# A two-layer hybrid decoder step: next-stage loads issued inside the stage before, and sample queries broadcast by row transfers

### What does this kernel compute?

```python
# layer 0: h = rms_norm(x); x = x + ab_mixer(h)      (stick-breaking heads, gated DeltaNet heads, w_out)
# layer 1: h = rms_norm(x); x = x + c_mixer(h)       (w_in_c projection, retention, w_out_c)
# every layer, after its mixer:
def mem_xattn(h, mk, mv, wq, wo):                    # h = rms_norm(x), 4 heads of 256, 256 memory tokens
    q = (h @ wq).reshape(b, t, XA_HEADS, XA_HEAD_DIM)
    s = jnp.einsum('bthd,bmhd->bhtm', q, mk) * (XA_HEAD_DIM ** -0.5)
    p = jax.nn.softmax(s, axis=-1)
    o = jnp.einsum('bhtm,bmhd->bthd', p, mv).reshape(b, t, XA_HEADS * XA_HEAD_DIM)
    return o @ wo                                    # x = x + this
# the prompt attends to keys and values made from mem_prompt; each sample token has its own cached mk, mv
```

### Which lines change?

Weight staging (`w_raw`), first input tiles (`in_raw`) and the semaphores of both now live for all stages, and `w_halves` / `w_words` are one space that `chain`, `cross_attend` and retention use in turn. A stage issues the next one's first two weight tiles, and where it can the first chunk of its inputs, the first head's query, key and value tiles and the first two cached pages, before it ends. In a `chain` the low part of the first weight tile is made by VectorE instead of GpSimd. The first 8 tiles of w_in_c move from `linear` into the `chain` of layer 0's cross attention, as a second pass. In `cross_attend` the 8 sample queries are transposed once into rows, stored to DRAM, and each row is read back onto all 128 partitions by a transfer of 512 KB; the dots read it from SBUF. The diff, cut to its core:

```diff
+    def early_weights(self, sp, first):
+        w, tile = first
+        for u in range(2):
+            sp.dma_start(self.raw[:, u, :], w[tile + u]).then_inc(self.raw_in[u], 16)
+    def early_inputs(self, sp, src, tile0):
+        for kt in range(KT):
+            sp.dma_start(self.y[:, kt, :], src[tile0 + kt, :, 0:CH]).then_inc(self.y_in[kt], 16)
+    def early_cross(self, xq, kv, kv0, mem_k, s0, layer):
+        def then(sp, t, mm_done, done, stored):
+            q, kk, vt, cached = cross_views(self)
+            if t == 1:
+                sp.wait_ge(mm_done, done - 1)
+                for dst, src in ((kk, kv[kv0:kv0 + 2]), (vt, kv[kv0 + 8:kv0 + 10])):
+                    sp.dma_start(dst[0], src.rearrange("t p n -> p t n")).then_inc(self.head0_in, 16)
+            if t == 3:
+                sp.wait_ge(mm_done, done - 2)
+                for u in range(2):
+                    sp.wait_ge(stored[u], 16 * 5)
+                sp.dma_start(q[0], xq[0:2, :, 0:T].rearrange("t p n -> p t n")).then_inc(self.head0_in, 16)
+            if t in (4, 5):
+                sp.wait_ge(mm_done, done - 1)
+                sp.dma_start(cached[t - 4], mem_k[s0 + t - 4].rearrange("(b p) n -> p b n", p=128)
+                             ).then_inc(self.cached_early[t - 4], 16)
...
+        def low(m):
+            return (lo_done, m) if m else (first_low, 1)
+        def split_low(eng, m):
+            eng.wait_ge(hi_done, m + 1)
+            return eng.tensor_tensor(w_lo[:, m % KT, :], raw[:, m % RAW, :], w_hi[:, m % KT, :].bitcast(f32), ALU.subtract)
...
-            weights(0)
-            inputs(0, 0)
-            weights(1)
-            for kt in range(1, KT):
-                inputs(0, kt)
+            if not ready:
+                for kt in range(KT):
+                    inputs(0, kt)
...
+                if next_weights and n == N - KT + 2:
+                    sp.wait_ge(*low(KT * len(passes) - 1))
+                    k.early_weights(sp, next_weights)
+                if then and N - KT < n <= N:
+                    then(sp, n - 1 - (N - KT), mm_done, n, stored)
...
-            for m in range(KT * len(passes)):
-                pool.wait_ge(hi_done, m + 1)
-                pool.tensor_tensor(w_lo[:, m % KT, :], raw[:, m % RAW, :], w_hi[:, m % KT, :].bitcast(f32),
-                                   ALU.subtract).then_inc(lo_done, 1)
+            for m in range(1, KT * len(passes)):
...
+            split_low(dve, 0).then_inc(first_low, 1)
...
+            k.early_weights(sp, next_weights)
...
-                sp.dma_start(cached[:, i % NKV], src.rearrange("(b p) n -> p b n", p=128)).then_inc(cached_in[i % NKV], 16)
+                sp.dma_start(cached[i % NKV], src.rearrange("(b p) n -> p b n", p=128)).then_inc(cached_in[i % NKV], 16)
+            def row(s):
+                if s >= NKV:
+                    sp.wait_ge(dot_done, s - NKV + 1)
+                sp.dma_start(q_all[:, s % NKV, :], row_dram[s:s + 1, :].broadcast_to((128, D))).then_inc(q_all_in[s % NKV], 16)
...
-            head(0)
             sp.dma_start(qs[:, :, :], xq[:, :, T:NT].rearrange("t p n -> p t n")).then_inc(q_in, 16)
-            cache(0)
-            cache(1)
             head(1)
             cache(2)
             cache(3)
+            sp.wait_ge(rows_copied, 1)
+            sp.dma_start(row_dram, q_rows[:, :, :].rearrange("s b n -> s (b n)")).then_inc(rows_stored, 16)
+            sp.wait_ge(rows_stored, 16)
+            for s in range(NKV):
+                row(s)
             for n in range(NBATCH):
                 if n >= 1:
                     store(n - 1)
+                for s in (2 * n + 2, 2 * n + 3):
+                    if NKV <= s < S:
+                        row(s)
                 if n % PER == 0 and 2 <= n // PER + 1 < XH:
                     head(n // PER + 1)
                 for j in range(2):
                     if NKV + 2 * n + j < 2 * S:
...
+            sp.wait_ge(stored[0], 16 * (NBATCH // 2))
+            k.early_inputs(sp, og, 0)
...
-                    pe.wait_ge(head_in[h % 2], 48 * (h // 2 + 1))
+                    pe.wait_ge(*((head_in[h % 2], 48 * (h // 2 + h % 2)) if h else (k.head0_in, 48 * (layer + 1))))
...
-            def rows(s):
-                if s == 0:
-                    pe.wait_ge(q_in, 16)
-                else:
-                    pe.wait_ge(dot_done, s)
+            def rows():
+                pe.wait_ge(q_in, 16)
                 for f in range(KT):
-                    last = pe.matmul(ps[:, 6 + f // 4, f % 4 * 128:f % 4 * 128 + 128],
-                                     qs[:, f, s:s + 1].broadcast_to((128, 128)), k.c("ident"), start=True, stop=True)
+                    last = pe.transpose(ps[0:S, 6 + f // 4, f % 4 * 128:f % 4 * 128 + 128], qs[:, f, :], k.c("ident"))
                 last.then_inc(rows_done, 1)
...
-                if n < MID and j != 1:
-                    rows(2 * n + j // 2)
...
+            rows()
...
-                dve.wait_ge(cached_in[s % NKV], 16 * (s // NKV + 1))
-                dve.wait_ge(rows_done, s + 1)
+                dve.wait_ge(*page_in(s))
+                dve.wait_ge(q_all_in[s % NKV], 16 * (s // NKV + 1))
...
-                        last = dve.scalar_tensor_tensor(prod[:, m, f], cached[:, s % NKV, m, f], 1.0,
-                                                        ps[:, 6 + h // 2, XD * (h % 2):XD * (h % 2) + XD], ALU.mult,
+                        last = dve.scalar_tensor_tensor(prod[:, m, f], cached[s % NKV][:, m, f], 1.0,
+                                                        q_all[:, s % NKV, f], ALU.mult,
...
+            act.wait_ge(rows_done, 1)
+            act.copy(q_rows[:, :, :], ps[0:S, 6:8, :]).then_inc(rows_copied, 1)
...
+            if h == RH - 1:
+                k.early_inputs(sp, og, 0)
...
+        def attention_next(layer):
+            return {"next_weights": (ins["w_xo"], KT * layer),
+                    "then": k.early_cross(xq, outs["mem_kv_t"], 16 * layer, ins["mem_k"], S * layer, layer)}
+        def cross_attention(layer):
+            cross_attend(k, xq, outs["mem_kv_t"], 16 * layer, ins["mem_k"], ins["mem_v"], S * layer, og, layer, q_rows[layer])
+        def attended(layer):
+            return Pass(ins["w_xo"], KT * layer, load=(og, 0))
+        project_out(Pass(ins["w_oab"], 0, load=(og, 0)), queries(0), **attention_next(0))
         cross_attention(0)
         if upto < 6:
             return
-        with ExitStack() as stack:
-            tiles = rotary_tiles(k, stack)
-            a, b = halves(NT)
-            with a as hi, b as lo:
-                linear(k, ins["w_c"], 0, C_TILES, hi, lo, norm=(gains, G_MIX + KT),
-                       funcs=((C_PLAIN, AF.Copy), (C_TILES - C_PLAIN, AF.Silu)), out=cc,
-                       beside=lambda pool, stored: first_rotation(k, pool, stored, cc, ins["rope"], tiles))
-            retention(k, cc, og, gains, ins["ret_const"], ins["ret_state"], outs["ret_p"], outs["ret_s"], tiles)
+        tiles = rotary_tiles(k)
+        a, b = halves(NT)
+        with a as hi, b as lo:
+            chain(k, (attended(0), Pass(ins["w_c"], 0, norm=(gains, G_MIX + KT), out=cc)), hi, lo, ready=True,
+                  next_weights=(ins["w_c"], KT))
...
+            linear(k, ins["w_c"], KT, C_TILES - KT, hi, lo, ((C_PLAIN - KT, AF.Copy), (C_TILES - C_PLAIN, AF.Silu)),
+                   cc[KT:C_TILES], w_hi, w_lo, (ins["w_oc"], 0),
+                   lambda pool, stored: first_rotation(k, pool, stored, cc, ins["rope"], tiles))
+        retention(k, cc, og, gains, ins["ret_const"], ins["ret_state"], outs["ret_p"], outs["ret_s"], tiles)
         if upto < 7:
             return
-        project_out(Pass(ins["w_oc"], 0, load=(og, 0)), Pass(ins["w_oc"], KT, load=(og, KT)), queries(1))
-        cross_attention(1, final=(gains, G_FINAL, outs["y_t"]))
+        project_out(Pass(ins["w_oc"], 0, load=(og, 0)), Pass(ins["w_oc"], KT, load=(og, KT)), queries(1), ready=True,
+                    **attention_next(1))
+        cross_attention(1)
```

More of the change, by code:

```diff
@@ L177, in inverse_root_mean, with linear @@
     act.activation(r[:, :], r[:, :], k.AF.Exp, scale=-0.5).then_inc(r_done, 1)
-def linear(k, w, w0, n_tiles, hi, lo, load=None, norm=None, fresh=None, funcs=(), out=None, resid=None, sumsq=False,
-           beside=None):
+def linear(k, w, w0, n_tiles, hi, lo, funcs, out, w_hi, w_lo, next_weights, beside):
     k.recycle()
-    nc, ALU, AF, f32, f32r, ps = k.nc, k.ALU, k.AF, k.f32, k.f32r, k.ps
-    SLOTS = 4
-    SUM_BANK = 3
+    nc, ALU, AF, f32, ps = k.nc, k.ALU, k.AF, k.f32, k.ps
+    assert n_tiles % 2 == 0
@@ L192, in linear @@
     with ExitStack() as ctx:
[L193 to L220, removed]
+        def sem(name):
+            return [k.semaphore(k.name(f"{name}{u}")) for u in range(2)]
+        raw, loaded, seen = k.raw, k.raw_in, list(k.raw_n)
+        stage = ctx.enter_context(nc.sbuf_tensor(k.name("stage"), [128, 2, NT], f32))
```

(123 more changed lines are left out.)

166 lines of the change are left out of this document (35 added, 131 removed).

### Where does the old version spend its time?

The page is one execution under the profiler, slowest core; times in us unless marked ns, Lnnn a source line. Parts: engine busy times, 40 slices in busy tenths (PEclk is TensorE's granted clock), DMA queues, the critical chain, the costliest instruction groups (busy, mean ns, idle before and its releaser), DMA issues. The chain is left out here.

```text
span 3254.7 us, 46399 instructions
## 1 busy us (share of the span) xinstructions
PE 2872.8 (88%) x17599; PEld 2544.0 (78%) x17599; DVE 1533.7 (47%) x2189; ACT 905.5 (28%) x1567; POOL 638.4 (20%) x552
## 2 busy tenths in 40 slices
PE   7989999677866888798888999999989898999888
PEld 7988888433436788698658999999878787999658
DVE  6367777676555673450434321111166544250433
ACT  5311112556852101331232100111223233231231
POOL 0002222455721221220020220000033302220020
PEclk9989999788987998799989999999989798999989
DMA  7378998776135002412651222222435554311751
GB/s 264 129 242 295 353 325 319 228 216 180 53 128 183 20 19 72 152 51 71 230 182 40 98 110 84 97 93 94 156 113 205 182 189 146 100 61 60 245 176 59
DMA packets 258409, 489.84 MB, mean 151 GB/s; under 512 B 39753, under 2 KB 125386, under 8 KB 257874
## 3 DMA queue, kind: packets, MB, share of 16 engines
q1 hardware_dynamic: 238930, 420.66, 38.3%
q0 software_dynamic: 15120, 51.46, 4.6%
q10 hardware_dynamic: 4176, 15.32, 1.2%
HBM read 378.83 MB, written 112.78 MB: 151 GB/s over the span
## 5 line engine op out<-in xcount | busy, mean ns | idle before, releaser
L731 PE MATMUL ps<-in_hi,w_hi 128*128 128x344 f32 x1344 | 437.2, 325 | 58.5 <-DVE in_lo L671 48.2
L733 PE MATMUL ps<-in_hi,w_lo 128*128 128x344 f32 x1344 | 433.1, 322 | 0.0
L732 PE MATMUL ps<-in_lo,w_hi 128*128 128x344 f32 x1344 | 432.8, 322 | 0.0
L414 PE MATMUL ps<-in_hi,w_hi 128*128 128x344 f32 x1152 | 369.7, 321 | 8.8 <-DVE in_lo L317 8.8
L415 PE MATMUL ps<-in_lo,w_hi 128*128 128x344 f32 x1152 | 368.9, 320 | 0.0
L416 PE MATMUL ps<-in_hi,w_lo 128*128 128x344 f32 x1152 | 368.8, 320 | 0.0
L731 PEld LDWEIGHTS ps<-in_hi,w_hi 128*128 128x128 f32 x1344 | 256.4, 191 | 61.7 <-DVE in_lo L671 48.9
L663 POOL TENSOR_TENSOR w_lo<-w_raw,w_hi 128x1024 fp32r<-128x1024 f32 x56 | 137.0, 2449 | 825.4 <-ACT w_hi L599 825.2
L732 PEld LDWEIGHTS ps<-in_lo,w_hi 128*128 128x128 f32 x1344 | 256.0, 190 | 0.8
L733 PEld LDWEIGHTS ps<-in_hi,w_lo 128*128 128x128 f32 x1344 | 256.1, 191 | 0.0
L1787 PE MATMUL ps<-in_hi,wv_hi 128*128 128x344 f32 x696 | 230.1, 331 | 2.0 <-DVE wv_lo L1635 2.0
(11 more groups left out here) (364 smaller groups left out, 5883.0 us busy)
## 6 DMA issues: line engine op xcount, KB each, us to landing
k_pages<-in_cache_k SPq DMA_DIRECT2D x256, 256.0 KB, 4.5
v_pages<-in_cache_v POOLq DMA_DIRECT2D x160, 256.0 KB, 5.4
cc<-stage SPq DMA_DIRECT2D x48, 516.0 KB, 2.7
v_pages<-in_cache_v SPq DMA_DIRECT2D x96, 256.0 KB, 3.0
w_raw<-in_w_c SPq DMA_DIRECT2D x48, 512.0 KB, 4.3
in_raw<-og SPq DMA_DIRECT2D x120, 172.0 KB, 3.6
kq_raw<-in_w_mem SPq DMA_DIRECT2D x32, 512.0 KB, 4.2
xs_kv<-in_mem_k SPq DMA_DIRECT2D x16, 1024.0 KB, 7.0
```

The costliest lines, as they stand in the source:

```text
L414: pe.matmul(o, w_hi[:, u, a:b], h, start=(kt == 0), stop=False)
L731: pe.matmul(acc(n), w_hi[:, t, a:b], h, start=(kt == 0), stop=False)
L732: pe.matmul(acc(n), w_hi[:, t, a:b], l, start=False, stop=False)
L733: last = pe.matmul(acc(n), w_lo[:, t, a:b], h, start=False, stop=(kt == KT - 1))
```

### What were the times without the change?

| quantity | value |
|---|---|
| median of three runs | 3255.89 us (3248.91 to 3258.88) |
| profiled execution, own time | 3256.4 us |
| its span in the trace | 3254.7 us |
| mean granted TensorE clock | 0.928 of full speed |
| TensorE matmul busy | 2872.8 us, 88% of the span |
| VectorE, ScalarE, GpSimd busy | 1533.7, 905.5, 638.4 us |
| moved by DMA | 489.84 MB, mean 151 GB/s |

### Faster or slower?

Run time went down by 1.1%.

The changed kernel took 3220.55 us, median of four runs (3210.79 to 3229.97), against 3257.39 us for the kernel before in the same comparison (3248.91 to 3263.59). The ratio is 0.9888, with a 95% interval of 0.9851 to 0.9926: about 36.5 us faster, half of the 71 us that were forecast, and 1.5 us inside the end of the range.

What follows compares the result with a forecast made beforehand. TensorE was taken to bound the kernel, idle mostly at stage starts while first operands load and are split. Terms 27 + 4 + 17 + 9 + 14 = 71 us, nearly all on the path, gave 3186 us, range 3152 to 3222.

Steps and rivals of the forecast that it cites:

- The start of the cross attentions: Two cross attentions' starts: 22.4 us waits for key and value tiles fall to some 5 with first head loaded ahead; 17 us off.
- The first chain: Start of the first of four chains, whose inputs still load late: 4 us off.
- The start of `linear`: Two stretches where linear starts lose 14 us; norming the first w_in_c tiles beside a chain's products takes 9 us off.
- The three chains that find weights and inputs in place: Starts of three of four chains: only cast, subtraction and block change stay, some 5 us of 14; 27 us off.
- The products of the sample queries: Cross attentions: 15.6 us of TensorE products and 17.3 us of VectorE waits go, 31 us in two layers; 14 counted.
- The fear that the dots wait for row transfers: Cross attentions: 512 KB rows queue behind 1 MB pages, 16 dots wait some 6 us each, 96 in all; 3280 us.

### Why the gain was half of the forecast

The kernel became 36.5 us faster (ratio 0.9888), where 71 us were forecast; the direction held, and the time lies 1.5 us inside the end of the range, 3222. With single runs of the changed kernel from 3210.79 to 3229.97 us, that it lies inside is luck: two terms of the sum, 41 us of the 71, were far off. The main cause of the gain is that the first loads of a stage are issued inside the stage before: with these loads put back to the start of each stage and everything else kept, the kernel took 3243.5 us against 3220.55, so some 23 of the 36.5 us are theirs (18 by the ratios 0.9943 and 0.9888), and the waits at the starts of the stages came back. The row transfers for the sample queries gave nothing: with the products put back alone the kernel took 3220.12 us.

Point by point:

- **The start of the cross attentions**, forecast 17 us: measured 14.2. The wait for key and value tiles vanished, and a gap of 5.1 and 3.5 us for the change of blocks stayed. Right.
- **The first chain**, whose inputs still load late, forecast 4 us: 3.6. Right.
- **The start of `linear`**, forecast 9 us because the first tiles of w_in_c get their norm beside a chain's products: 7.5, from the start of the chain ahead of it to its end. The size is right, the reason only in part: with the tiles moved and the loads late again, this stretch was 2.1 us shorter than before, so by the traces most of the 7.5 us hangs on the early loads.
- **The three chains that find weights and inputs in place**, forecast 27 us, from some 14 to some 5 us each: the gaps ahead of their first products became 9.7 us shorter, and with the second wait behind, for the first weights, their waits fell from 42.1 to 28.7 us, 13.4 of the 27. With the loads put back they were 42.0. This term of the sum was mis-sized. The gap behind a cross attention is 7.6 us and was 10.8. The wait row named the VectorE subtraction as releaser, and the forecast took most of what lay behind it for loading. In the timeline only 2.21 us of it was waiting for the weights' transfer; about 3 us went to the last store of the stage before with the change of blocks, 1.28 us to an activation table load, 1.04 us to the cast and the rest to subtractions, and none of these is saved because a load starts earlier. Of the 3.2 us saved behind a cross attention some 0.7 are not even the loads': with these put back, and the first weight tile's subtraction still on VectorE, the gap was 10.2 us.
- **The products of the sample queries**, forecast 14 of 31 us: the two cross attentions became 4.5 us shorter by the traces, 1.1 us of it in the part where the products stood, and with the products put back alone the whole took the same time. This step failed. It reasoned that TensorE's 15.6 us a layer and VectorE's 17.3 us of waits for it lay on the path. They lay in the shadow of another round: scores, maxima on VectorE, exponentials on ScalarE, then ScalarE's copy of the batch's transposed weights, then outputs. TensorE had 8.0 us a layer of waits for that copy beside the products, and 15.2 without them; the output products also took longer (685 instead of 634 ns each), in stretches whose granted clock was 0.77 to 0.92 instead of 1.00. The copy stood behind the next batch's exponentials in ScalarE's order. With it ahead of them the wait fell to 5.5 us, yet the time was 3217.1 us, no measurable gain: the third head's tiles then came 8.3 and 10.0 us late, issued late on the queue and carried by DMA engines that were busy without a break, and the outputs of a later batch ran at a granted clock of 0.57. Cutting the eight row transfers to one there (all samples then read the first one's query) halved that wait and brought 3200.98 us, though the ratios, 0.9828 and 0.9861, overlap in their intervals; cutting them with the copy left late brought nothing (3222.4 us). Two limits lay one behind the other, and the change took work from neither.
- **The fear that the dots wait for row transfers**, 96 us in all: not seen. The dots waited 0.5 us for a row in the first layer and 1.4 us in the second.
- **Retention**, not in the sum: 8.2 us longer in the profiled execution. Its first three heads took 296.1 us before and 303.6 after, but 301.8, 298.8, 301.5, 291.5, 298.8 and 297.5 in six other kernels that differ from the changed one only outside these heads. So most of the difference lies within what the same code takes; an effect of the tiles' new places of a few us is not excluded by one trace of the kernel before. The length of a head goes with the granted clock: over these kernels, heads of 89.9 to 92.3 us ran at 0.89 or 0.90, heads of 101 to 105 us at 0.81 to 0.84. Three heads as stretches (length; busy us and count of TensorE, its weight loads, VectorE, ScalarE and GpSimd; granted clock, DMA share, GB/s): the second before the change, the second after it, and the first of the kernel with the products put back:

```profile
2437.27:2527.13 89.86, 80.32 (x568) 70.96 (x569) 54.67 (x95) 28.45 (x53) 30.21 (x14) 0.90 0.58 196
```

```profile
2409.57:2510.72 101.15, 86.68 (x568) 76.46 (x569) 59.70 (x95) 28.68 (x53) 30.01 (x14) 0.84 0.51 174
```

```profile
2310.73:2402.63 91.90, 80.66 (x569) 70.95 (x569) 61.22 (x95) 28.47 (x53) 30.34 (x14) 0.89 0.57 192
```

What pulls the clock down in a head is not shown. In the second head of the changed kernel four short VectorE operations met GpSimd's rotation:

```profile
2432.33 2.36 POOL L2872 TENSOR_TENSOR w_words<-w_words 128x1032 f32<-128x1032 f32 x1 [8.20 <-DMA w_words<-cc]
2432.37 9.75 DVE L3129 SCALAR_TENSOR_TENSOR ret_out<-ret_y,gains_sb,ret_gate 128x128 f32<-128x128 f32 x4
...
2448.09 1.14 DVE L3129 SCALAR_TENSOR_TENSOR ret_out<-ret_y,gains_sb,ret_gate 128x128 f32<-128x128 f32 x4
```

The four take 9.75 us beside GpSimd and 1.14 us without it. The Trainium skill, page "SBUF — State Buffer", section "Who interferes with whom", states that a VectorE instruction with two inputs in SBUF contends with a GpSimd instruction that reads SBUF, and that the port pair they share is an exclusive lock; the trace agrees, with about one GpSimd operation of 2.4 us per VectorE operation. But this meeting alone does not set a head's length: of the three heads above, VectorE was busy longest, 61.22 us, in one of the short ones.

What stays open: of the 36.5 us, the early loads account for 18 to 23 by the run without them, with some 15 us to either side (an estimate from the intervals of the two ratios). In that run the tiles of w_in_c stay moved, and their stretch was 2.1 us shorter than before. No run accounts for the other 11 to 16 us, which lie within the spread of the timed runs, some 10 us to either side. Also open are what lowers the clock in a retention head, and whether the third head's tiles, issued earlier on the queue, would let the copy's earlier place pay.

### What carries over to other kernels?

A wait row names the last link of a chain; before the whole wait is booked as load time, read the timeline of the stage's first microseconds and price each link, for only the link that moves is saved. Work on the bottleneck engine is worth removing only where it does not stand in that engine's own wait: compare the loop's period with the sum of the engine's work, and look for the wait that will take the freed time. Replacing products by broadcast transfers spends bytes, so read the DMA share of that stretch first: here the engines went from two thirds to nine tenths busy, and once the copy came earlier, the tiles of the next head were late.

### What did the runs show that was not expected?

- Work that costs no time can hold the clock. In the first cross attention the granted clock was 1.00 with the products in four stretches of 8 us of its first half, and 0.77 to 0.92 without them; with the products put back it was 1.00 again, and the time was the same, 3220.12 and 3220.55 us.
- A stage on the critical path can vary by 12 us with its own code unchanged: in the changed kernel and six others with the same code for it, the first three retention heads took 291.5 to 303.6 us, single heads 91.9 us at a granted clock of 0.89 to 105.1 us at 0.81.
- VectorE and GpSimd also met at the start of the chains: in the kernel before, the first input's subtraction on VectorE took 2.38 us beside GpSimd's weight subtraction, and 0.52 us a little later without it.
